# FFN 2's gate and up products as seven block products, with the weights' sums and parts made by Pool

### Which function is being tuned?

```python
def swiglu(x, w_gate, w_up, w_down):
    return (jax.nn.silu(x @ w_gate) * (x @ w_up)) @ w_down
...
    x = x + (merged @ p['w_out']).astype(x.dtype)
    x = x + 0.5 * swiglu(rmsnorm(x, p['g_ffn2']), p['ffn2_gate'], p['ffn2_up'], p['ffn2_down'])
```

### Which lines change?

A gate tile and an up tile of 128 output channels, each over 1,024 input channels, are taken together as a matrix of two by two blocks: rows gate and up, columns the even and the odd channel tiles. The activations are two by two blocks as well: even and odd channel tiles by the early and the late 516 tokens. The product of the two is made of seven block products in place of eight (a Strassen-Winograd form). Each has four channel tiles, three part products and two PSUM banks of 258 columns: 24 matmuls, 168 for a pair. Pool forms four sums of weight blocks for each pair, and the high and low parts of seven weight blocks, each 128 x 512. VectorE and ScalarE form seven activation blocks (`b11`, `t1`, `b21`, `t2`, `t3`, `b22`, `t4`) once, in high and low parts, where the two parts of the normed input stood; in pair 0 Pool makes the low part of one of them. For each pair ScalarE copies three products from PSUM and VectorE adds the others to them.

The gated activations of 18 of the 22 pairs, and x, go to DRAM and come back for the down products, which are done at the end in blocks of 4, 6, 6 and 6 tiles, with as many matmuls and the same shapes as before. FFN 2's first weights are no longer loaded and split during the merge.

```diff
-            ahead.load(sp, g, uo + DT)
...
-            ahead.split(pool, g, uo + DT)
...
+HALF = TOK // 2
+QB = HALF // 2
+BODY = 14
+FREED = (-6, -5, -2, -1, 0, 1, 2, 3, 4, 5, 6, 7, 10, 11)
+RING = (0, 1, 2, 3, 0, 1, 2, 3, 0, 1, 2, 3, 2, 3)
+PROD = (("b11", "x", True), ("t1", "z", True), ("t2", "x", False), ("b21", "y", True), ("t3", "x", False),
+        ("b22", "z", False), ("t4", "x", False))
...
+def mixed_dve(v, g, gcol, n0, update):
...
+    for k in range(DT):
+        pair = k // 2
+        p, q = g.x[:, 2 * pair, :], g.x[:, 2 * pair + 1, :]
+        update(v, k)
+        if k % 2 == 0:
+            d = g.rstd[:, early if pair % 2 == 0 else late]
+            v.tensor_tensor(d, p[:, late], p[:, early], ALU.subtract).then_inc(g.b_mixed, 1)
+            v.wait_ge(g.b_mixed, 4 * pair + 1)
+            low(pair, 0, p[:, early], gain(k))
+            low(pair, 1, d, gain(k))
+            square_sum(v, g, n0, k, g.ssum2, g.tmp2)
+        else:
+            v.wait_ge(g.b_scaled, 2 * pair + 1)
+            v.scalar_tensor_tensor(p[:, late], q[:, late], gain(k), p[:, late], ALU.mult, ALU.subtract)\
+                .then_inc(g.b_mixed, 1)
+            v.wait_ge(g.b_mixed, 4 * pair + 2)
+            mix(p[:, early], gain(k - 1), p[:, late], ALU.add, 4 * pair + 3)
+            low(pair, 2, q[:, early], gain(k))
+            low(pair, 3, p[:, early], None)
+            square_sum(v, g, n0, k, g.ssum2, g.tmp2)
+            v.wait_ge(g.x_stored[1], 16 * (pair + 1))
+            mix(q[:, early], gain(k), p[:, early], ALU.subtract, 4 * pair + 4)
...
+    def source(n):
+        par, k = (n // 7) % 2, n % 7
+        return (part(par, 0, 0), sums(0), sums(1), part(par, 0, 1), part(par, 1, 0), sums(1), part(par, 1, 1))[k]
+    SUM_OF = (None, "s1", "s2", None, "s3", "s4", None)
...
+    @block.gpsimd
+    def _(pool):
+        def hi_of(i, b, n):
+            pair = 2 * b + n // 7
+            freed = 14 * b + FREED[n % BODY] + (BODY if n >= BODY else 0)
+            if b == 0 and n < 4:
+                pool.wait_ge(g.unit_done, last_done - (1 if n < 2 else 0))
+            else:
+                pool.wait_ge(g.st_done, i * 14 + (freed + 1))
+            what = SUM_OF[n % 7]
+            if what:
+                g.st_sum.wait(pool, i, pair, what)
+            else:
+                pool.wait_ge(g.st_in[(n // 7) % 2], i * 16 + 16 * (pair // 2 + 1))
+            pool.tensor_tensor(ring(g.whi, n), source(n), g.zero.unsqueeze(2).to_broadcast([P, 4, P]), ALU.add)\
+                .then_inc(g.st_hi, 1)
+        def lo(i, b, n):
+            hi_of(i, b, n)
+            pool.wait_ge(g.st_hi, i * 14 + (14 * b + n + 1))
+            pool.tensor_tensor(ring(g.wlo, n), source(n), ring(g.whi, n).bitcast(F32), ALU.subtract).then_inc(g.st_lo, 1)
+        def total(name, out, x, y, op):
+            pool.tensor_tensor(out, x, y, op).then_inc(g.st_sum.sem, 1)
+        def body(i, b):
+            for j in range(2):
+                pair, n = 2 * b + j, 7 * j
+                a11, a12, a21, a22 = (part(j, r, c) for r in range(2) for c in range(2))
+                pool.wait_ge(g.st_in[j], i * 16 + 16 * (b + 1))
+                total("s1", sums(0), a21, a22, ALU.add)
+                g.st_sum.wait(pool, i, pair, "s1")
+                total("s2", sums(1), sums(0), a11, ALU.subtract)
+                lo(i, b, n)
+                lo(i, b, n + 1)
+                total("s3", a21, a11, a21, ALU.subtract)
+                lo(i, b, n + 2)
+                lo(i, b, n + 3)
+                total("s4", sums(1), a12, sums(1), ALU.subtract)
+                if pair == 0:
+                    for q in range(DT // 2):
+                        pool.wait_ge(g.b_hi, B0 + 16 + 4 + q + 1)
+                        hi, low = g.hb["b22"]
+                        pool.tensor_tensor(low[:, q, :], g.x[:, 2 * q + 1, xa[1]], hi[:, q, :].bitcast(F32), ALU.subtract)\
+                            .then_inc(g.b22_lo, 1)
+                lo(i, b, n + 4)
+                lo(i, b, n + 5)
+                lo(i, b, n + 6)
+        bodies(pool, body)
+        for u in range(len(DOWN_BLOCKS) * DT):
+            n = DOWN_BLOCKS[u // DT][1] * P
+            s = u % 2
+            pool.wait_ge(g.w_in[s], 16 * ((u0 + u) // 2 + 1))
+            pool.wait_ge(g.unit_done, u0 + u + 1)
+            if u < 2:
+                pool.wait_ge(g.st_done, 7 * NP - 4 + 4 * u)
+            pool.tensor_tensor(g.whi[:, s, 0:n], g.wraw[:, s, 0:n], g.zero.to_broadcast([P, n]), ALU.add)\
+                .then_inc(g.w_hi, 1)
+            pool.wait_ge(g.w_hi, u0 + u + 1)
+            pool.tensor_tensor(g.wlo[:, s, 0:n], g.wraw[:, s, 0:n], g.whi[:, s, 0:n].bitcast(F32), ALU.subtract)\
+                .then_inc(g.w_split, 1)
...
+            for j in range(2):
+                pair = 2 * b + j
+                G = [halves(g.gate[:, j, x]) for x in xa]
+                U = [halves(g.upv[:, j, x]) for x in xa]
+                R = [halves(g.rstd[:, x]) for x in xa]
+                done(v, i, pair, 3)
+                g.st_copy.wait(v, i, pair, "p1")
+                on(v.tensor_tensor(G[0], two("y", j), G[0], ALU.add))
+                g.st_up.wait(v, i, pair, "g1a")
+                on(v.tensor_tensor(G[0], G[0], R[0], ALU.mult))
+                done(v, i, pair, 4)
+                g.st_copy.wait(v, i, pair, "p5")
+                on(v.tensor_tensor(U[1], two("x", j), U[1], ALU.add))
+                g.st_up.wait(v, i, pair, "u2a")
+                on(v.tensor_tensor(U[1], U[1], R[1], ALU.mult))
+                done(v, i, pair, 5)
+                g.st_copy.wait(v, i, pair, "u2")
+                on(v.tensor_tensor(G[1], two("z", j), G[1], ALU.add))
+                g.st_up.wait(v, i, pair, "g2a")
+                on(v.tensor_tensor(G[1], G[1], R[1], ALU.mult))
+                done(v, i, pair, 6)
+                on(v.tensor_tensor(U[0], two("x", j), R[0], ALU.mult))
+                g.st_up.wait(v, i, pair, "u1")
+                g.st_copy.wait(v, i, pair, "silu1")
+                on(v.tensor_tensor(G[0], G[0], U[0], ALU.mult))
+                g.st_copy.wait(v, i, pair, "silu2")
+                on(v.tensor_tensor(G[1], G[1], U[1], ALU.mult))
...
+                    pe.wait_ge(g.st_lo, i * 14 + (7 * pair + n + 1))
+                    r, b0 = 7 * j + n, bank(where, j)
+                    xhi, xlo = g.hb[name]
+                    for k in range(DT // 2):
+                        ready(pair, n, k)
+                        for w, x, first in ((g.whi, xhi, True), (g.whi, xlo, False), (g.wlo, xhi, False)):
+                            for c in range(2):
+                                last = pe.matmul(g.ps[:, b0 + c, 0:QB], ring(w, r, k), x[:, k, c * QB:(c + 1) * QB],
+                                                 start=start and k == 0 and first,
+                                                 stop=k == DT // 2 - 1 and w is g.wlo, skip_group_check=not start)
+                    last.then_inc(g.st_done, 1)
...
-        merge_block(nc, g, a["w_a"], a["w_out"], gate_dram, wb_dram, x_dram, ahead(a["ffn2_up"], DT), block)
-        ffn_block(nc, g, a["ffn2_up"], a["ffn2_down"], V_G2, loaded=True, normed=True, block=block,
-                  after={"sync": final_out, "scalar": final_act, "down": final_down, "vector": final_dve,
-                         "tensor": final_pe})
+        update, updated = merge_block(nc, g, a["w_a"], a["w_out"], gate_dram, wb_dram, x_dram, block)
+        f0 = list(g.uses)
+        strassen_ffn(nc, g, a["ffn2_up"], a["ffn2_down"], V_G2, n1 - 1, a_dram, x_dram,
+                     {"sync": final_out, "scalar": final_act, "square": final_square, "vector": final_dve,
+                      "tensor": final_pe}, update, updated, block)
```

More of the change, by code:

```diff
@@ L2545, in plan_merge, with merge_block @@
     g.m_ready, g.m_hi, g.m_split = S("merged_ready"), S("merged_hi"), S("merged_split")
-def merge_block(nc, g, w_a, w_out, gate_dram, wb_dram, x_dram, ahead, block):
+def merge_block(nc, g, w_a, w_out, gate_dram, wb_dram, x_dram, block):
     ua = g.units
@@ L2590, in _ @@
                 act.dma_start(g.x[:, k, :], x_dram[:, k, :]).then_inc(g.x_in[k], 16)
[L2591 to L2594, removed]
         @block.vector
@@ L2615, in _ @@
                                 ALU.subtract).then_inc(g.m_split, 1)
[L2616 to L2624, removed]
         @block.tensor
@@ L2637, in merge_block, with update, updated @@
     g.uses = [n + DT // 2 for n in use_o]
+    def update(v, n):
+        v.wait_ge(g.x_in[n], 32)
+        v.wait_ge(g.unit_done, uo + n + 1 + WSLOTS)
+        v.scalar_tensor_tensor(blocks(g.x[:, n, :]), acc(g, n % 2), 0.5, blocks(g.x[:, n, :]),
+                               ALU.mult, ALU.add).then_inc(g.set_free[n % 2], 1)
+        v.wait_ge(g.set_free[n % 2], use_o[n % 2] + n // 2 + 2)
+    def updated(act, k):
+        act.wait_ge(g.set_free[k % 2], use_o[k % 2] + k // 2 + 2)
+    return update, updated
@@ new lines @@
+HALF = TOK // 2
+QB = HALF // 2
+NP = FT
+BODY = 14
```

(425 more changed lines are left out.)

2 lines of the change are left out of this document (removed).

### Where does the old version spend its time?

The page is one execution under the profiler, slowest core; times in us unless marked ns, Lnnn a source line. Parts: engine busy times, 40 slices in busy tenths (PEclk is TensorE's granted clock), DMA queues, the critical chain, the costliest instruction groups (busy, mean ns, idle before and its releaser), DMA issues. The chain is left out here.

```text
span 2585.0 us, 48066 instructions
## 1 busy us (share of the span) xinstructions
PE 2490.9 (96%) x20890; PEld 2437.1 (94%) x20890; DVE 1152.5 (45%) x1600; ACT 437.2 (17%) x793; POOL 908.2 (35%) x447
## 2 busy tenths in 40 slices
PE   6999999999999999999997999799999999999996
PEld 6999999999999999999986888799999999999996
DVE  5751861752254555633564666546321221122224
ACT  3000000000020000102444665212110000000010
POOL 3443344344343344223410002144343443434332
PEclk9999999999999999999998999799999999999998
DMA  3111211212115525323532010341111111111112
GB/s 126 49 45 53 73 63 51 65 52 62 43 47 185 107 91 175 91 67 118 164 113 47 17 32 4 117 173 44 46 43 47 49 45 45 49 40 50 49 39 76
DMA packets 84277, 184.24 MB, mean 71 GB/s; under 512 B 15728, under 2 KB 38896, under 8 KB 83376
## 3 DMA queue, kind: packets, MB, share of 16 engines
q1 hardware_dynamic: 60048, 134.71, 17.1%
q10 hardware_dynamic: 24096, 47.59, 5.6%
HBM read 140.65 MB, written 40.46 MB: 70 GB/s over the span
## 5 line engine op out<-in xcount | busy, mean ns | idle before, releaser
L177 POOL TENSOR_TENSOR whi<-wraw,small 128x1024 fp32r<-128x1024 f32 (+3 forms) x214 | 361.9, 1691 | 1335.9 <-PE ps L211 1273.9
L211 PE MATMUL ps<-hhi,whi 128*128 128x344 f32 x2928 | 628.1, 323 | 19.5 <-POOL wlo L180 17.7
L211 PE MATMUL ps<-hlo,whi 128*128 128x344 f32 x2928 | 624.5, 322 | 0.0
L211 PE MATMUL ps<-hhi,wlo 128*128 128x344 f32 x2928 | 621.3, 321 | 0.0
L180 POOL TENSOR_TENSOR wlo<-wraw,whi 128x1024 fp32r<-128x1024 f32 (+3 forms) x214 | 525.8, 2457 | 16.8
L211 PEld LDWEIGHTS ps<-hhi,whi 128*128 128x128 f32 x2928 | 495.4, 189 | 21.3 <-issue 19.1
L211 PEld LDWEIGHTS ps<-hlo,whi 128*128 128x128 f32 x2928 | 498.6, 190 | 0.0
L211 PEld LDWEIGHTS ps<-hhi,wlo 128*128 128x128 f32 x2928 | 491.1, 189 | 0.0
L211 PE MATMUL ps<-ahi,whi 128*128 128x344 f32 x1056 | 223.8, 320 | 0.0
L211 PE MATMUL ps<-alo,whi 128*128 128x344 f32 x1056 | 223.5, 320 | 0.0
L211 PE MATMUL ps<-ahi,wlo 128*128 128x344 f32 x1056 | 223.0, 319 | 0.0
(11 more groups left out here) (375 smaller groups left out, 2619.2 us busy)
## 6 DMA issues: line engine op xcount, KB each, us to landing
wraw<-ffn_up SPq DMA_DIRECT2D x88, 512.0 KB, 3.5
wraw<-ffn_down SPq DMA_DIRECT2D x32, 384.0 KB, 3.1
wraw<-ffn_down SPq DMA_DIRECT2D x32, 320.0 KB, 2.9
wraw<-w_mix SPq DMA_DIRECT2D x18, 512.0 KB, 3.6
gates<-gate_out ACTq DMA_DIRECT2D x16, 516.0 KB, 2.7
wraw<-w_gates SPq DMA_DIRECT2D x16, 512.0 KB, 3.6
f_mixed<-fmix ACTq DMA_DIRECT2D x14, 516.0 KB, 3.7
rw_f<-f_mixed SPq DMA_DIRECT2D x8, 896.0 KB, 6.4
```

What stands on the lines that cost most here:

```text
L177: pool.tensor_tensor(g.whi[:, s, 0:n], g.wraw[:, s, 0:n], g.zero.to_broadcast([P, n]), ALU.add).then_inc(g.w_hi, 1)
L211: last = pe.matmul(g.ps[:, 3 * bank_set + b, 0:BLK], w[:, s, k * P:(k + 1) * P], x(k, b), start=(k == 0 and first), stop=(k == kt - 1 and ...
```

### How fast was the old version?

| | before |
|---|---|
| time, median of 3 runs | 2576.51 us (2575.5 to 2580.07) |
| span of the profiled execution | 2585.0 us |
| TensorE matmul, busy | 2490.9 us (96%) |
| TensorE weight load, busy | 2437.1 us (94%) |
| VectorE, busy | 1152.5 us (45%) |
| ScalarE, busy | 437.2 us (17%) |
| Pool, busy | 908.2 us (35%) |
| HBM read and written | 140.65 MB and 40.46 MB |

### What happened to the run time?

New time over old: 1.0173, so slower.

The kernel takes 2624.27 us (median of 4 runs, 2614.12 to 2626.68); the kernel before takes 2577.4 us (median of 4 runs, 2575.5 to 2580.07). The ratio is 1.0173, with a 95% interval from 1.0153 to 1.0192: slower by 47 us.

The account below looks back on a forecast made before the run. Pool was taken to bound the gate and up pairs: 22 pairs at 24.3 us take 535 us, 35 us more than before, plus 10 us for start and end, giving 2,621 us, 8 times in 10 between 2,580 and 2,665.

Parts of the forecast that it names:

- TensorE's matmul shrinks with its columns: Gate and up matmuls: time follows columns, 0.118 us each at 258 columns, 19.9 us a pair, saving 62 us for TensorE alone.
- Pool needs 22.7 to 25.9 us a pair: Gate and up pairs: Pool's sums and weight parts need more time than TensorE; at 24.3 us, 22 pairs take 535 us.
- The seven high parts: Pool's first parts of seven weight blocks in each pair, priced at 1.04 us each.
- The wait of 0.07 us after every operation: Pool in each pair: each operation waits some 0.07 us for the one before, 1.3 us more a pair.
- An operation with two full operands: Pool's 11 such operations a pair: 1.28 us each in one instance, 1.571 us on average where VectorE is busy.
- Start and end cost 10 us: Pair 0's waits and extra Pool operations, and down products starting on tiles from DRAM: 10 us, an estimate.
- The strongest way to another outcome: Pool's operations on 128-blocks take clearly less, TensorE binds at 19.9 us a pair, about 2,525 us; faster by over 0.2%: 0.11.

### Why was the prediction right?

The main cause of the 47 us is Pool. The seven-product form leaves TensorE 20.2 us of matmuls for a pair of gate and up tiles, where it had 22.7, but Pool must make four sums and seven pairs of high and low parts for it, and is busy 23.2 us a pair; the pairs come every 24.2 us. Four runs show it. With the high parts written by ScalarE in place of Pool the kernel took 2555.87 us, 68 us less, and was faster than before the change. With two of the four sums left out it took 2587.42 us, 37 us less. With VectorE's SBUF operations cut to two columns, which takes nothing from TensorE and lets Pool run undisturbed, it took 2584.28 us, 40 us less. With the weight slots used in another order, so that Pool waits for no product, it took 2614.17 us, only 10 us less. In 384 us from the middle of the stage TensorE waited 37.7 us, all of it for Pool's low parts.

The steps, one by one:

- *TensorE's matmul shrinks with its columns, 0.118 us for 258.* Right: two of them start 0.241 us apart from the next two, 0.1205 us each, against 0.158 for 344 columns. The gain of some 55 us that this makes possible (22 pairs times 2.5 us) is real: with the high parts on ScalarE, and a pair every 20.8 us in the middle of the stage, the kernel ends 22 us below the one before.
- *Pool needs 22.7 to 25.9 us a pair, 24.3 near the middle, and so sets the pace.* Right: 24.2 us in the middle of the stage, and 24.6 on average from pair 1 to pair 21 (516 us). That the sum came within 0.1 us of it is luck in part, as three terms inside it were off and made up for each other. The seven high parts were priced at 1.04 us throughout; they take 1.15 on average, 0.8 us a pair more, as VectorE holds them up too. The wait of 0.07 us after every operation is there only where an operation needs the one before it, as a low part needs its high part; otherwise the next operation starts some 0.05 us before the record of the last one ends, so 1.3 us a pair was too much. And Pool's waits for TensorE, 10.8 us in 16 pairs or 0.7 us a pair, were not foreseen.
- *An operation with two full operands costs 1.28 us undisturbed, up to 1.571 on average beside VectorE.* Right in size: the mean is 1.41 us, where the middle of the range is 1.43. A run shows the cause: with VectorE's SBUF operations cut to two columns the groups of two-operand operations average 1.28 to 1.31 us and the high parts 1.04, and 40 us are gone. VectorE's operations with one operand in PSUM do not take part: they keep 0.696 us beside a busy Pool, while those with both operands in SBUF take 0.98 to 1.61 on average for the same 516 columns. The Trainium skill, page "SBUF — State Buffer", section "Who interferes with whom", states that a VectorE instruction with two SBUF inputs contends with a Pool instruction that reads SBUF, as its second input comes through a read interface that the two engines share, and that one with at most one SBUF input, outside the two-port modes, does not contend. The trace agrees, with the numbers just given.
- *Start and end cost 10 us.* About right, for a term that no row gave: 7 us. Pair 0, with the norm, takes 33.3 us against 27.1 before (22.7 for a pair and 4.4 for the norm's matmuls), 6 us more; the down products come out even (251 us for 250). In pair 0 TensorE waits 5.2 us, until Pool has written the next low part (TensorE goes on at 1,816.06 us, the low part ends at 1,815.96), and Pool came to it late, behind its extra operations, of which three take 4.67 us; and it waits 1.06 and 3.68 us for VectorE's steps of the norm.
- *The strongest way to another outcome: Pool's operations cheaper than read, TensorE binding, 2,525 us.* It did not come about. With VectorE out of the way Pool's operations take 1.04 and 1.28 us, and Pool is busy 21 us a pair, still more than TensorE's 20.2. So with both parts of the weights on Pool TensorE's shorter matmuls never came to bind: that run still ended at 1.0018 of the kernel before.

As sums from the two traces: from FFN 2's first matmul to its last, 800 us after and 754 before. Of the 46 us, 39 are in pairs 1 to 21 (516 us for 477), 6 in pair 0 and the norm, 1 in the down products. The spans of the two traces are only 40 us apart, because the profiled execution of the kernel before was 6 us longer outside this stretch.

### What carries over to other kernels?

When a change takes work from the engine that binds and gives work to one that has time, count the other engine's operations per turn of the loop, at the size they will have, beside the binding engine's new time, not its old one: Pool's 41% became 96% through both. Price that engine's operations as they run beside its neighbour, not alone; here the neighbour brought two-operand operations of 1.28 us to means of up to 1.74, high parts of 1.04 us to 1.15, and cost 40 us. And a cheap place for a third of the load may already stand idle: ScalarE was busy 13% of the stage, and giving it the high parts, from pair 2 on, turned 47 us of loss into 22 us of gain.

### What did the runs show of the hardware beyond this?

VectorE's smallest operations suffer most. The norm's steps on 86 x 12 numbers, beside a busy Pool in pair 0 and alone at the end, in the kernel after, with Pool's operations of that time behind them:

```profile
1816.02 0.96 DVE L233 SCALAR_TENSOR_TENSOR small<-small 86x12 f32<-86x12 f32 x1
1817.02 0.17 DVE L231 SCALAR_TENSOR_TENSOR small<-small 86x12 f32<-86x12 f32 x1
1817.22 1.16 DVE L232 TENSOR_TENSOR small<-small 86x12 f32<-86x12 f32 x1
...
2604.25 0.17 DVE L232 TENSOR_TENSOR small<-small 86x12 f32<-86x12 f32 x1
2604.45 0.17 DVE L233 SCALAR_TENSOR_TENSOR small<-small 86x12 f32<-86x12 f32 x1
```

```profile
1815.93 1.03 POOL L2953 TENSOR_TENSOR whi<-weights_sum,small 128x512 fp32r<-128x512 f32 x1
1817.04 1.32 POOL L2959 TENSOR_TENSOR wlo<-weights_sum,whi 128x512 fp32r<-128x512 f32 x1
```

A step of 0.17 us that starts while an operation of Pool runs ends with it: at 1,816.98 and 1,818.38 us, where Pool's end at 1,816.96 and 1,818.36. The step between them, at 1,817.02 us, began while Pool stood between two operations, and took its 0.17 us. Thirteen such steps, about 11 us in pair 0 where they take 2.6 us alone, stand in the chain of waits to TensorE there.

TensorE's clock fell in some of the waits. After a wait of 2.63 us for Pool, at 1,860.81 us, the granted clock of the next stretch was 0.79, and after one of 5.20 us, before 1,816.06, two matmuls of 258 columns started 0.43 us apart from the next two, where they start 0.241 us apart at full clock: the lower of the two levels, 1.2 GHz for 2.4. In the stretch behind that wait the granted clock was 0.50. Windows and timeline of the kernel after:

```profile
1816.00:1820.00 4.00, 3.94 (x18) 3.97 (x19) 3.81 (x6) 0.00 (x0) 3.84 (x4) 0.50 0.00 0
...
1862.00:1868.00 6.00, 6.00 (x42) 6.00 (x42) 0.00 (x0) 0.60 (x1) 5.84 (x6) 0.79 0.23 91
1868.00:1874.00 6.00, 6.00 (x52) 6.00 (x52) 0.00 (x0) 1.20 (x2) 5.84 (x6) 1.00 0.00 0
```

```profile
1816.63 0.63 PE L3170 MATMUL ps<-t_lo,whi 128*128 128x258 f32 x2
1817.06 0.63 PE L3170 MATMUL ps<-t_hi,wlo 128*128 128x258 f32 x2
...
1834.83 0.40 PE L3170 MATMUL ps<-t_lo,whi 128*128 128x258 f32 x2
1835.07 0.40 PE L3170 MATMUL ps<-t_hi,wlo 128*128 128x258 f32 x2
```

The length of the wait alone does not decide it. With the weight slots used in turn, TensorE waited 2.73 us for Pool until 1,900.22 us, and the clock behind that stayed at 1.00:

```profile
1900.22 0.51 PE L3179 MATMUL ps<-b_hi,whi 128*128 128x258 f32 x2 [2.73 <-POOL wlo L2967]
```

```profile
1902.00:1908.00 6.00, 5.59 (x47) 5.38 (x46) 0.00 (x0) 1.20 (x2) 5.84 (x6) 1.00 0.17 70
```

The mean over the stage was 0.95. Little of the 47 us can come from it: with the slots in turn the clock was 1.00 and 0.98 in the two halves of the stage, and that kernel was only 10 us faster. A lower clock makes a TensorE that waits look busier than its work is: 172.9 us of 192, where the 7.9 pairs of that time are 160 us of matmuls at full clock.
